# A kernel's small first section moved into the section behind it, with projections that wait block by block

### What does this kernel compute?

```python
def trunk_layer(x, cond, ctx, lp, lam_init):
    mod = (jax.nn.silu(cond) @ lp['w_ada'] + lp['b_ada'])[:, None, :]      # w_ada: 1024 x 6144
    sh1, sc1, g1, sh2, sc2, g2 = jnp.split(mod, 6, axis=-1)
    h = rmsnorm(x, lp['g_norm1']) * (1 + sc1) + sh1
    mix, new_ctx = mixers(h, lp, lam_init, ctx)
    x = x + g1 * mix
    h = rmsnorm(x, lp['g_norm2']) * (1 + sc2) + sh2
    x = x + g2 * moe(h, lp)
    return x, new_ctx

def mixers(h, lp, lam_init, ctx):
    p = h @ lp['w_in']                                                     # w_in: 1024 x 3600
    naq, nak, nav, dfq, dfk, dfv, mq, mk, mv, mo, mg = jnp.split(p, in_splits(), axis=-1)
    ...
    gates = (mg.reshape(B, L, 4, ML_HEADS).transpose(2, 0, 3, 1).astype(F32)
             + lp['ml_gate_b'].astype(F32)[:, None, :, None])
    ...
def mlstm_bidir(q, k, v, gates, C0, n0, m0):
    ig_f, fg_f, ig_b, fg_b = gates[0], gates[1], gates[2], gates[3]
    hf, (Cf, nf, mf) = mlstm_chunked(q, k, v, ig_f, jax.nn.log_sigmoid(fg_f), C0[:, 0], n0[:, 0], m0[:, 0])
    ...
```

### What does the change do?

The first section is gone; its work stands at the head of layer 0's attention section. The modulation weights land in memory that the projections' results, the bias table and others use later (`wide`), so layer 0's bias table is loaded after the second group's weights, behind the last modulation product. The squares wait for x, the first scaling goes ahead of the modulation columns on VectorE. The row of biases of the first group is added first instead of last. In both layers a projection of the first group waits for its own block of hT; the narrow product follows the first projection, its sum the second, and Exp and Ln of the gates come behind two copies of projections.

```diff
+        for first, later in (("half_ready", "tab_ready"), ("x0_in", "down_in0"), ("x12_in", "down_in1"), ("first_mm", "sh_mm"),
+                             ("first_row", "sh_hid"), ("first_tr", "sh_tr"), ("first_col", "sh_trev")):
+            S[first] = S[later]
+        first_in = [S[name] for name in ("more_up0", "more_up1", "more_up2", "more_up3")]
...
-        def ada_step(pe, bank, k, rows):
+        def ada_step(pe, bank, k, rows, opens=True):
...
-                mm = pe.matmul(PS[32 * j:32 * j + 32, bank, :], cond[:, k, :], rows[:, BLOCKS[j]], start=(k == 0), stop=False)
+                mm = pe.matmul(PS[32 * j:32 * j + 32, bank, :], cond[:, k, :], rows[:, BLOCKS[j]], start=(opens and k == 0), stop=(not opens and k == KC - 1))
...
-        with ExitStack() as sec:
-            raw = sb("raw0", [P, 4, 2, 2048], ctx=sec)
...
-                    sp.wait_ge(loaded, 32)
...
-            end_section()
...
-        def norm_dve(dve):
-            for t in range(T):
+        def norm_dve(dve, blocks=range(T)):
+            for t in blocks:
...
+                wide = sb("wide", [P, T * 2560 + 4096 + 2048 + 1536 + 1536], ctx=sec)
...
+                raw = wide[:, 0:16384].rearrange("p (u c n) -> p u c n", u=4, c=2)
...
                     def _(sp):
+                        if l == 0:
+                            sp.dma_start(cond[:, :, :], A["cond"]).then_inc(S["cond_in"], 16)
+                            for u in range(4):
+                                src = A["w_ada"][0, u * 256:(u + 1) * 256, 0:2048]
+                                sp.dma_start(raw[:, u, :, :], src.rearrange("(c p) n -> p c n", p=P)).then_inc(first_in[u], 16)
+                            sp.dma_start(x[:, 0, :], A["x_prompt"][0]).then_inc(S["x0_in"], 16)
+                            sp.dma_start(x[:, 1:3, :], A["x_sample"][0].rearrange("(t p) d -> p t d", p=P)).then_inc(S["x12_in"], 16)
...
-                        sp.dma_start(bias[:, :, :, :], A["na_bias"][l]).then_inc(S["bias_in"], 16)
+                        if l:
+                            sp.dma_start(bias[:, :, :, :], A["na_bias"][l]).then_inc(S["bias_in"], 16)
...
                                 weights("w_in", g)
+                            if l == 0 and g == 1:
+                                sp.wait_ge(S["first_mm"], 1)
+                                sp.dma_start(bias[:, :, :, :], A["na_bias"][l]).then_inc(S["bias_in"], 16)
...
                     def _(act):
                         a = Chain(act, chain_s)
+                        if l == 0:
+                            act.wait_ge(S["cond_in"], 16)
+                            act.activation(cond[:, :, :], cond[:, :, :], ACT.Silu).then_inc(S["csilu"], 1)
+                            act.dma_start(cst[:, :], A["consts"][:, 0:C_TAB]).then_inc(S["consts_in"], 16)
+                            act.dma_start(brow0, A["b_ada"][0:1, 0:2048]).then_inc(S["consts_in"], 16)
+                            act.dma_start(gcol[:, :, :, :], A["gcol"]).then_inc(S["gcol_in"], 16)
+                            act.wait_ge(S["x0_in"], 16)
+                            act.wait_ge(S["x12_in"], 16)
                         norm_act(act, 0)
+                        if l == 0:
+                            act.wait_ge(S["first_col"], 1)
                         norm_ev_act(act, l, 0, hT)
-
-                        act.wait_ge(S["exp_in"], 1)
-                        a(act.activation(e1, e1, ACT.Exp, scale=-1.0))
-                        act.activation(e1, e1, ACT.Ln, bias=ones[:, 0:1]).then_inc(S["exp_out"], 1)
...
                                 u += 1
+                                if u == 2:
+                                    act.wait_ge(S["exp_in"], 1)
+                                    a(act.activation(e1, e1, ACT.Exp, scale=-1.0))
+                                    act.activation(e1, e1, ACT.Ln, bias=ones[:, 0:1]).then_inc(S["exp_out"], 1)
...
+                        if l == 0:
+                            pe.wait_ge(S["csilu"], 1)
+                            pe.wait_ge(S["consts_in"], 32)
+                            ada_bias(pe, 6, brow0, True)
+                            for u0 in range(4):
+                                pe.wait_ge(first_in[u0], 16)
+                                for c in range(2):
+                                    mm = ada_step(pe, 6, 2 * u0 + c, raw[:, u0, c, :], False)
+                            mm.then_inc(S["first_mm"], 1)
+                            pe.wait_ge(S["first_row"], 1)
+                            ada_turn(pe, 6, modr0).then_inc(S["first_tr"], 1)
                         norm_pe(pe)
-
-                        pe.wait_ge(S["tail_in"], 16)
-                        narrow(pe, 6, wtail, hT).then_inc(S["tail_part"], 1)
...
                         def project(u, t, last_chunk):
 
                             nonlocal n
+                            if u < T:
+                                pe.wait_ge(S["hT_s"], 4 * (u + 1))
+                                pe.wait_ge(S["hT_v"], 4 * (u + 1))
...
                                 project(u, t, t == T - 1)
                                 if u == 0:
+                                    pe.wait_ge(S["tail_in"], 16)
+                                    narrow(pe, 6, wtail, hT).then_inc(S["tail_part"], 1)
+                                if u == 1:
                                     pe.wait_ge(S["tail_low"], 1)
                                     narrow_sum(pe, 7, tail_parts, 16).then_inc(S["tail_mm"], 1)
...
                         v = Chain(dve, chain_v)
-                        norm_dve(dve)
+                        if l == 0:
+                            dve.wait_ge(S["first_mm"], 1)
+                            dve.tensor_copy(modr0[:, :], PS[:, 6, :]).then_inc(S["first_row"], 1)
+                            dve.wait_ge(S["x0_in"], 16)
+                            norm_dve(dve, (0,))
+                            dve.wait_ge(S["gcol_in"], 16)
+                            dve.wait_ge(S["first_tr"], 1)
+                            ada_columns(v, 6, 0, 0)
+                            dve.sem_inc(S["first_col"], 1)
+                            dve.wait_ge(S["x12_in"], 16)
+                            norm_dve(dve, (1, 2))
+                        else:
+                            norm_dve(dve)
                         norm_ev_dve(dve, l, 0, hT)
```

More of the change, by code:

```diff
@@ L176, in program @@
         landed = [sem(f"slot_landed{i}") for i in range(NRING)]
-        ring0 = [sem(f"ada_landed{i}") for i in range(4)]
+        ring0 = [sem(f"ada_landed{i}") for i in range(3)]
         slot_used = sem("slot_used")
@@ L242, in program, with ada_bias @@
         BLOCKS = (slice(0, 512), slice(512, 1024), slice(1024, 1536), slice(1536, 2048))
-        def ada_step(pe, bank, k, rows):
+        def ada_step(pe, bank, k, rows, opens=True):
             for j in range(4):
-                mm = pe.matmul(PS[32 * j:32 * j + 32, bank, :], cond[:, k, :], rows[:, BLOCKS[j]], start=(k == 0), stop=False)
+                mm = pe.matmul(PS[32 * j:32 * j + 32, bank, :], cond[:, k, :], rows[:, BLOCKS[j]], start=(opens and k == 0), stop=(not opens and k == KC - 1))
             return mm
-        def ada_bias(pe, bank, row):
+        def ada_bias(pe, bank, row, opens=False):
             for j in range(4):
-                mm = pe.matmul(PS[32 * j:32 * j + 32, bank, :], ones[0:1, 0:32], row[0:1, BLOCKS[j]], start=False, stop=True)
+                mm = pe.matmul(PS[32 * j:32 * j + 32, bank, :], ones[0:1, 0:32], row[0:1, BLOCKS[j]], start=opens, stop=not opens)
             return mm
@@ L418, in program @@
                 hT = sb("hT", [P, KC, T * P], ctx=sec)
[L419 to L423, removed]
+                wide = sb("wide", [P, T * 2560 + 4096 + 2048 + 1536 + 1536], ctx=sec)
+                at = T * 2560
+                p = wide[:, 0:at].rearrange("p (t n) -> p t n", t=T)
+                attT = wide[:, at:at + 4096].rearrange("p (i n) -> p i n", i=8)
+                bias = wide[:, at + 4096:at + 6144].rearrange("p (t h n) -> p t h n", t=2, h=NAH)
+                W1 = wide[:, at + 6144:at + 7680].rearrange("p (a n) -> p a n", a=4)
+                W2 = wide[:, at + 7680:at + 9216].rearrange("p (a n) -> p a n", a=4)
+                raw = wide[:, 0:16384].rearrange("p (u c n) -> p u c n", u=4, c=2)
                 PT = sb("PT", [P, 2, 384], ctx=sec)
@@ L435, in program @@
                 modr = (late[0][:, 2048:2560], sb("modr", [P, 512], ctx=sec))
+                brow0, modr0 = hT[0:1, 0:6, :].rearrange("p k n -> p (k n)")[:, 0:2048], modr[1]
                 wtail = sb("wtail", [P, KC, 32], ctx=sec)
@@ L569, in _ @@
                     def _(pool):
+                        if l == 0:
+                            pool.memset(nhalf, -0.5).then_inc(S["half_ready"], 1)
+                            pool.wait_ge(S["half_ready"], 1)
                         norm_pool(pool, Chain(pool, chain_p))
```

### What did one profiled run look like?

How to read it: one execution, slowest core, us unless ns; L and a number is a source line. 1 busy time by engine, 2 the same in 40 slices (tenths; PEclk the granted TensorE clock), 3 DMA queues, 4 the chain that set the end, 5 groups by cost and what they waited for, 6 DMA issues and landing times. The chain is left out here.

```text
span 1327.6 us, 16391 instructions
## 1 busy us (share of the span) xinstructions
PE 1233.1 (93%) x6112; PEld 599.5 (45%) x6112; DVE 567.9 (43%) x1270; ACT 297.2 (22%) x664; POOL 131.2 (10%) x127
## 2 busy tenths in 40 slices
PE   3899999989979999999997998998979999999996
PEld 0443444456544444444444444556636444444443
DVE  0232322346655344444353432335655444444444
ACT  0301122342130121121113113334213121121120
POOL 0001300022111000000001040003211100000000
PEclk9899999998989999999998999998999999999999
DMA  7877754540049999999976321111006999999996
GB/s 317 333 300 275 276 223 189 207 175 0 16 183 395 400 416 423 423 423 423 418 290 249 127 79 63 64 63 64 17 9 272 409 411 423 423 422 422 424 385 241
DMA packets 50529, 354.27 MB, mean 267 GB/s; under 512 B 7934, under 2 KB 8830, under 8 KB 22286
## 3 DMA queue, kind: packets, MB, share of 16 engines
q1 hardware_dynamic: 42450, 332.85, 62.4%
q0 software_dynamic: 7712, 19.94, 4.2%
q10 hardware_dynamic: 290, 0.44, 0.1%
HBM read 353.69 MB, written 6.86 MB: 272 GB/s over the span
## 5 line engine op out<-in xcount | busy, mean ns | idle before, releaser
L826 PE MATMUL PS<-ringA,hT 128*128 128x512 f32 x672 | 298.8, 599 | 0.3 <-PE PS L826 0.3
L1687 PE MATMUL PS<-raw,tokB 128*32 128x512 f32 (+1 forms) x1472 | 240.8, 594 | 0.1
L826 PEld LDWEIGHTS PS<-ringA,hT 128*128 128x128 f32 x672 | 125.3, 191 | 165.2 <-issue 164.8
L1972 DVE TENSOR_TENSOR acc<-acc,PS 128x512 f32<-128x512 f32 x192 | 123.3, 684 | 127.6 <-PE PS L1654 123.0
L1687 PEld LDWEIGHTS PS<-raw,tokB 128*32 128x32 f32 (+1 forms) x1472 | 72.4, 123 | 152.4 <-issue 151.0
L1693 PE MATMUL PS<-rawd,ringB 128*32 128x512 f32 (+1 forms) x736 | 127.5, 617 | 0.5 <-ACT ringB L1570 0.5
L1513 POOL DMA_INDIRECT tokB<-h_rows,idxi x38 | 38.2, 1004 | 552.7 <-DVEq L1893 476.1
L1654 PE MATMUL PS<-yh,PTb 128*128 128x512 f32 x192 | 88.7, 462 | 0.2
L1982 DVE SCALAR_TENSOR_TENSOR ringB<-PS,gs,ringB 128x256 f32<-128x256 f32 x34 | 16.5, 484 | 146.2 <-ACT ringB L1567 146.2
L1575 ACT ACTIVATE yh<-PS 128x1024 fp32r<-128x1024 f32 x34 | 34.8, 1023 | 196.7 <-PE PS L1654 185.8
L1654 PE MATMUL PS<-yl,PTb 128*128 128x512 f32 x192 | 76.0, 396 | 0.0
(11 more groups left out here) (327 smaller groups left out, 1406.3 us busy)
## 6 DMA issues: line engine op xcount, KB each, us to landing
raw<-in_w_up SPq DMA_DIRECT2D x64, 2048.0 KB, 15.8
rawd<-in_w_down SPq DMA_DIRECT2D x64, 1024.0 KB, 14.8
late<-in_w_ada SPq DMA_DIRECT2D x30, 1024.0 KB, 6.5
ringA<-in_w_in SPq DMA_DIRECT2D x28, 1024.0 KB, 6.9
raw<-in_w_up SPq DMA_DIRECT2D x32, 512.0 KB, 10.0
gate<-in_w_ada SPq DMA_DIRECT2D x10, 1024.0 KB
raw<-in_w_ada SPq DMA_DIRECT2D x4, 2048.0 KB, 13.9
ringA<-in_w_out SPq DMA_DIRECT2D x8, 1024.0 KB, 4.9
```

What stands on the lines that cost most here:

```text
L826: mm = pe.matmul(PS[:, proj_bank(u), :], hT[:, k, t * P:(t + 1) * P], ring[:, s, c * 512:(c + 1) * 512], start=(k == 0), stop=(k == 7))
L1687: mm = pe.matmul(PS[rows, 0, :], hTe[:, k, rows], raw[:, b, i, k, :], start=(k == 0), stop=(k == KC - 1))
L1972: return dve.tensor_tensor(at, at, PS[:, 6 + half, :], ALU.add)
```

### How fast was the old version?

| | |
|---|---|
| time, median of 3 runs (lowest to highest) | 1329.04 us (1328.83 to 1330.48) |
| the profiled execution's own time | 1329.51 us |
| its span in the profile | 1327.6 us |
| TensorE busy | 1233.1 us, 93% |
| VectorE, ScalarE, GpSimd busy | 567.9, 297.2, 131.2 us |
| DMA, read and written over the span | 272 GB/s |
| granted TensorE clock, mean of the span | 0.971 of full speed |

### Faster or slower?

Faster: a run takes 0.58% less time than it did.

The changed kernel takes 1323.65 us (median of seven executions; 1319.05 to 1325.22) against 1329.71 us before (seven; 1328.83 to 1332.46): 6.1 us less, a ratio of 0.9942 (95% interval 0.9928 to 0.9957). In a second comparison, made for the last experiment, it took 1319.66 against 1330.88 us, a ratio of 0.9919 (0.9896 to 0.9942). The profiled execution took 1323.91 us, its span is 1321.9 us at a mean granted clock of 0.972; before, 1327.6 us at 0.971.

What follows compares the result with a forecast made beforehand. The prediction took a chain at the kernel's start, not a busy engine, as the bound; gains of 4.4 + 0.6 + 1.5 + 0.5 = 7.0 us took 1329.0 to 1322.0 us, range 1319.0 to 1326.0.

Steps and rivals of the forecast that it cites:

- The norm starts when x has landed, not behind a section's end: Layer 0's start: with the small section gone, ScalarE's squares wait for x alone and start about 4.4 us earlier.
- The waits for modulation blocks: Layer 0, TensorE's waits of 1.42 and 0.4 us: transfers come earlier, without the bias table ahead; some 1.5 us go.
- The projections that wait block by block: First projection no longer waits for the narrow gate product: about 0.6 us in layer 0, 0.5 us in layer 1.
- The exponentials behind two copies: Gates' exponentials in both layers: moved behind two copies on an engine that mostly waits, worth zero.
- TensorE carries the shift on: Behind the start of layer 0: TensorE, nearly always busy, passes the earlier start on to the end; sum 7.0 us.
- The strongest way to slower: Both layers: later exponentials and later bias table hold TensorE or VectorE about 5 us each, for 1332; slower had chance 0.03.

Runs made afterwards that it cites:

- the last experiment: The changed kernel timed beside the changed kernel with the old order of narrow product, projections and exponentials put back: 1319.66 against 1322.11 us.

### Why was the prediction right?

The changed kernel was forecast at 1322.0 us, 7.0 us faster; it measured 1323.65 against 1329.71, 6.1 us faster (and 11.2 us faster in a second comparison, 1319.66 against 1330.88). The main cause is that the norm and the modulation blocks of layer 0 no longer wait for the small section's end and for the bias table, so its projections start earlier: the twelfth starts 7.26 us earlier (143.65 for 150.91), and from there to the end the two programs run the same work, but for the order in layer 1. With the section merged and the table late, but the old order of narrow product, projections and exponentials, the kernel took 1322.98 against 1332.01 us, and 1322.11 against 1330.88 in a second comparison. Part by part:

- **The norm starts when x has landed, not behind a section's end: forecast 4.4 us, measured 3.6 to 4.1.** ScalarE's first square moved from 32.92 to 29.14 us, where it waits for the transfer of x. The forecast had x in memory at 28 to 28.5 us; it was counted from bytes and rate, and the landing came 0.6 to 1.1 us later. With the merge and the old order, the twelfth projection started 5.7 us earlier; 3.7 of that is the earlier norm and 2.1 the next term. In two other traces with the small section, where its last products ran at a clock of 0.50, the transposes started 1.2 us later still, and against these the merge gained 4.8 to 5.0 us: it also takes the products, and with them the clock at that point, out of the norm's way, which the forecast did not name.
- **The waits for modulation blocks: forecast 1.5 us, measured 2.06.** They came from the bias table of 1.05 MB that stood ahead of these blocks in the queue. With the table moved behind the second group's weights and nothing else changed, the two waits of 0.36 and 1.42 us vanished and the distance from the transposes to the second projection fell from 19.06 to 17.00 us. The forecast put part of this down to the transfers starting earlier; with the merge and the old order the same distance is 16.98, so there that part is nothing. It is the new order that uses the earlier start: by an estimate from landings, the late table alone would have left it a wait of about 1.6 us.
- **The projections that wait block by block: forecast 0.6 us in layer 0 and 0.5 in layer 1, measured 1.1 to 1.5 and 0.7 to 0.8.** The forecast counted only the narrow product's wait (0.50 us in the kernel before); with the old order this product held TensorE for 2.19 us, with the new one for 1.34. In layer 0 the term holds only together with earlier modulation blocks: with the new order alone, in the kernel before, TensorE came to them about 1.5 us sooner and waited 1.93 us instead of 0.36, and the time was the same within its interval (ratio 1.0012, 0.9995 to 1.003).
- **The exponentials behind two copies: forecast zero, and that is right of the whole, though not because ScalarE has room.** Put back ahead of the copies, they made the third projection wait 1.30 us in layer 0 and 3.16 us in layer 1, because the sum of the narrow product now stands behind the second projection and the first copy would wait for it. Their move takes away a cost that the new order brings.
- **TensorE carries the shift on: right in the work, not in the clock.** In the profiled executions 4.5 of the 7.3 us were given back between the twelfth and the fourteenth projection, where the granted clock fell to 0.50 (1.2 GHz) for 13.6 us; one projection took 10.14 instead of 7.13 us. Later sections returned 2.9 us, 0.8 of it by the new order in layer 1. The same instructions took 29.24 to 35.40 us there in eight traces of six kernels, with grants between 1.00 and 0.81 in the mean. Ahead of the fall TensorE had worked 2.4 of 4 us, between transposes that waited for copies; where the clock did not fall it had worked as much.

That the time came out so near the forecast is in part luck. The four gains measure 3.7, 2.1, 1.5 and 0.8 us, 8.1 in all against 7.0: the first came short and the others were sized too small. Then the clock, which the forecast did not count, took 4.5 us in one pair of traces, and the two comparisons of times differ by 5 us (6.1 and 11.2).

The strongest way to slower, a wait of about 5 us in each layer for the later exponentials or the later bias table, did not come: no such wait stands in the changed kernel's rows.

Of the clock, the Trainium skill (TensorE: Matmul & The Clock Gate, "Part 1: The HAM clock gate") says that the gate's check of TensorE's activity runs freely and does not start anew with a kernel. That fits the same instructions meeting different grants; it does not explain that two traces of the changed kernel agreed (35.35 and 35.40 us) and two of the kernel with the merge and the old order as well (29.24 and 29.25). These are two executions of each kernel; the changed kernel's fastest, of 1318.7 to 1319.9 us, have no profile. What decides the fall here stays open: no run held the quiet stretch busy.

### What carries over to other kernels?

A gain at the start of a chain is worth what the next wait lets through: the new order by itself paid nothing (a ratio of 1.0012) while the transfer that the next step waits for stayed where it was, and what stands ahead of a transfer in its queue could be tested by moving that alone. Count a landing from the profile's own landing times: reckoned from bytes and rate, x was 0.6 to 1.1 us too early. Measure a small gain at a point before the first fall of the clock (here the start of the twelfth projection), and then follow section by section where it goes; two single times differ by as much as the clock's falls are worth. Where a producer moves behind other work, the consumers' places in the other engines' programs have to move with it.

### What did the runs show of the hardware?

The same instructions, in the same order on every engine, took 29.24, 30.87, 33.78 or 35.35 us for one stretch, by the granted clock alone (means of 1.00, 0.94, 0.85 and 0.81 in the windows). One kernel's executions on one chip spread from 1318.7 to 1325.8 us with mean grants of 0.977 to 0.973, about as much as the whole change is worth. The start of a program also varied: with the small section of its own, the first transposes started at 35.84 us where the section's last modulation products ran at a granted clock of 1.00 (1.92 us), and at 37.04 and 37.08 us where they ran mostly at 0.50 (3.42 and 3.41 us); with the merge, they started between 32.06 and 32.23 us at either clock.
